# Values product of an attention kernel: one full-width product per key tile, or two column tiles of 64

## What was changed

The values product is split by head: each head's 64 value columns are the weights of a product of their own, over that head's 128 probabilities, and write partitions 0 to 63 or 64 to 127 of bank 5. Each step now fills 128 columns of the bank in place of 256. ScalarE copies all 128 partitions of two steps at once, and VectorE's copy, its signal and the waits on it are gone.

```diff
@@ TensorE, a step of the attention stage
                     if sj % 2 == 0:
-                        fill(5, (a_o, (p, sj + 1)), (d_o, (p, sj + 1)))
+                        fill(5, (a_o, (p, sj + 1)))
                     for jk in range(2):
-                        mm = t.matmul(pb[5][:, (sj % 2) * 256:(sj % 2) * 256 + 256], lhsT=vT[:, nb + jk, a * 128:(a + 1) * 128],
-                                      rhs=pT[sj % 2][:, jk, :, :].rearrange("p a b -> p (a b)"), start=jk == 0, stop=jk == 1)
+                        for e2 in range(2):
+                            lo = a * 128 + e2 * 64
+                            mm = t.matmul(pb[5][64 * e2:64 * e2 + 64, (sj % 2) * 128:(sj % 2 + 1) * 128], lhsT=vT[:, nb + jk, lo:lo + 64],
+                                          rhs=pT[sj % 2][:, jk, e2, :], start=jk == 0, stop=jk == 1, skip_group_check=True)
                     mm.then_inc(mm_o.sem, mm_o.up((p, sj)))
@@ TensorE, ahead of the merge
             t.wait_ge(a_o.sem, a_o.at((p, 63)))
-            t.wait_ge(d_o.sem, d_o.at((p, 63)))
@@ ScalarE
-                    a.activation(out=q[p][0:64, hp_:hp_ + 2, nb * 128:(nb + 1) * 128],
-                                 in_=pb[5][0:64, :].rearrange("p (s e n) -> p s e n", s=2, e=2)[:, :, 0, :], func=AF.Copy).then_inc(
+                    a.activation(out=q[p][:, hp_:hp_ + 2, nb * 128:(nb + 1) * 128],
+                                 in_=pb[5][:, 0:256].rearrange("p (s n) -> p s n", s=2), func=AF.Copy).then_inc(
                         a_o.sem, a_o.up((p, sj)))
@@ VectorE
-                if s_ >= 3 and s_ % 2 == 1:
-                    sj = s_ - 2
-                    nb, hp_ = sj // 8, sj % 8 - 1
-                    v.wait_ge(mm_o.sem, mm_o.at((p, sj)))
-                    v.tensor_copy(out=q[p][64:128, hp_:hp_ + 2, nb * 128:(nb + 1) * 128],
-                                  in_=pb[5][64:128, :].rearrange("p (s e n) -> p s e n", s=2, e=2)[:, :, 1, :]).then_inc(
-                        d_o.sem, d_o.up((p, sj)))
```

More of the change, by code:

```diff
@@ L298, in emit @@
     d_e = sig("d_sink_less_max")
-    d_s, d_pd, d_o, d_g, d_prev = (sig(n) for n in ("d_score", "d_pdiag", "d_o", "d_gate", "d_prev"))
+    d_s, d_pd, d_g, d_prev = (sig(n) for n in ("d_score", "d_pdiag", "d_gate", "d_prev"))
     d_y, d_yc, d_zg, d_zf, d_gl = (sig(n) for n in ("d_y", "d_ycube", "d_zg", "d_zf", "d_glusum"))
```

## What the kernel has to compute

```python
scores = jnp.einsum('bnqhgd,bnkhd->bnhgqk', q, kk).astype(jnp.float32)
scores = scores * (HEAD_DIM ** -0.5) + bias          # 128 queries against 256 banded keys
...
p = jnp.exp(scores - m[..., None])
denom = jnp.sum(p, axis=-1) + jnp.exp(sink - m)
p = (p / denom[..., None]).astype(vv.dtype)
o = jnp.einsum('bnhgqk,bnkhd->bnqhgd', p, vv)        # HEAD_DIM = 64, 16 query heads, 4 key/value heads
...
merged = jax.nn.sigmoid(gate_a) * y_attn + jax.nn.sigmoid(gate_s) * y_ssm
```

## Where the time went without the edit

| | before |
|---|---|
| median time | 3519.91 us |
| profiled execution: its own time, and the span of its slowest core | 3518.48 us, 3516.9 us |
| TensorE busy (products) | 3218.5 us, 92% |
| VectorE busy | 1478.2 us, 42% |
| ScalarE busy | 855.0 us, 24% |
| TensorE busy in the window 2140 to 2400 us (attention, second half) | 256.91 of 260 us |
| VectorE, ScalarE busy in that window | 161.42 us, 146.21 us |
| VectorE's copy of the product (L1821), 64 times | 427 ns median |
| ScalarE's copy of the product (L1149), 64 times | 366 ns median |
| idle of TensorE before the merge's products (L833), both halves | 2.1 us, ended by VectorE's copy |

### Its profile

One profiled execution on the slowest core, in us unless ns is written; L12 is line 12 of the kernel. 1 busy time (PEld: TensorE's weight loads), 2 busy tenths in 40 slices (PEclk: granted clock), 3 DMA queues, 4 the chain that ended last, 5 costly groups with the idle time before them and its releaser, 6 DMA issues.

```text
span 3516.9 us, 50112 instructions; the slowest of 8 cores (3510.6 to 3516.9 us)
## 1 busy us (share of the span) xinstructions
PE 3218.5 (92%) x17740; PEld 1539.5 (44%) x17740; DVE 1478.2 (42%) x3181; ACT 855.0 (24%) x1920; POOL 145.6 (4%) x266
## 2 busy tenths in 40 slices
PE   2545699999999999999999989999999999999997
PEld 1433344444444444444444535454444444444443
DVE  5565636656643222312225457657452212222225
ACT  2323314553023001011015125551141010010111
POOL 1000000000000000000000000000000000000000
PEclk9766799999999999999999999999999999999998
DMA  9746154687976544544444952325525443443442
GB/s 205 174 111 163 49 98 92 117 146 154 182 122 118 96 80 79 117 80 100 96 80 125 222 113 43 73 52 140 109 49 96 73 82 73 75 82 72 78 79 96
DMA packets 47903, 368.58 MB, mean 105 GB/s; under 512 B 5296, under 2 KB 5296, under 8 KB 10032
## 3 DMA queue, kind: packets, MB, share of 16 engines
q0 software_dynamic: 37584, 267.67, 42.7%
q1 hardware_dynamic: 10080, 97.72, 8.2%
HBM read 608.89 MB, written 24.12 MB: 180 GB/s over the span
## 4 chain that ended last, share of the span: by engine, by line
PE 83%; DVE 10%; issue 3%; ACT 2%; DMA 1%; DVEq 0%; ACTq 0%; SPq 0%; POOLq 0%
PE pb L847 54%; PE pb L789 12%; PE pb L543 4%; PE pb L833 3%; PE pb L837 2%; DVE Z L1228 1%; PE pb L624 1%; DMA ring<-w_u 1%; DVE xr L1236 1%; PE pb L561 1%; PE pb L748 1%; PE pb L800 1%; DVE tre L1228 1%; DVE P L1228 1%; PE pb L811 1%
## 5 line engine op out<-in xcount | busy, mean ns | idle before, releaser
L847 PE MATMUL pb<-hh,ring 128*128 128x512 bf16 x4096 | 889.3, 379 | 5.9 <-ACT hh L1166 5.9
L847 PE MATMUL pb<-hid,ring 128*128 128x512 bf16 x4096 | 887.3, 379 | 0.0
L847 PEld LDWEIGHTS pb<-hh,ring 128*128 128x128 bf16 x4096 | 400.3, 98 | 492.6 <-issue 13.5
L847 PEld LDWEIGHTS pb<-hid,ring 128*128 128x128 bf16 x4096 | 400.8, 98 | 482.2 <-issue 1.1
L1236 DVE SCALAR_TENSOR_TENSOR xr<-pb,mod,xr 128x512 f32<-128x512 f32 x320 | 240.3, 751 | 730.9 <-PE pb L847 729.2
L1228 DVE TENSOR_TENSOR hid<-rl 128x512 bf16<-128x512 f32 x256 | 177.3, 692 | 696.0 <-ACT rl L1187 695.8
L789 PE MATMUL pb<-h,ring 128*128 128x512 bf16 x2048 | 466.3, 381 | 0.0
L1187 ACT ACTIVATE rl<-pb 128x512 f32<-128x512 f32 x256 | 152.8, 597 | 1180.3 <-PE pb L847 1180.3
L789 PEld LDWEIGHTS pb<-h,ring 128*128 128x128 bf16 x2048 | 200.0, 98 | 242.6 <-issue 5.3
L543 PE MATMUL pb<-h,ring 128*128 128x512 bf16 x896 | 204.7, 390 | 27.9 <-DVE kz L1669 15.0
L847 PE MATMUL pb<-mg,ring 128*128 128x512 bf16 x1024 | 222.8, 379 | 1.1 <-DVE sqm L1236 1.1
(11 more groups left out here) (291 smaller groups left out, 2368.0 us busy)
## 6 DMA issues: line engine op xcount, KB each, us to landing
ring<-w POOLq DMA_DIRECT2D x128, 1024.0 KB, 8.4
ring_a<-w_ada POOLq DMA_DIRECT2D x48, 1024.0 KB, 12.5
xst<-xp SPq DMA_DIRECT2D x8, 2048.0 KB, 15.1
ring<-w_ga POOLq DMA_DIRECT2D x16, 1024.0 KB, 8.6
ring<-w_gs POOLq DMA_DIRECT2D x16, 1024.0 KB, 8.8
xr<-x SPq DMA_DIRECT2D x8, 2048.0 KB, 16.3
ring<-w_o POOLq DMA_DIRECT2D x16, 1024.0 KB, 11.1
xs<-x SPq DMA_DIRECT2D x16, 1024.0 KB, 5.2
```

Of the source, the lines that this page charges most:

```text
L847: mm = t.matmul(pb[b][:], lhsT=ring[i][:, kc, mc * 128:(mc + 1) * 128], rhs=src[:, kc, cols], start=kc == 0, stop=kc == 15)
```

## Expected

TensorE was taken to set the time in the two attention stages. About 16 us more over the steps, less at some first-stage steps, and perhaps 1 us won at stage ends summed to some 12 us more: 3532 us, between 3506 and 3546.

## On the chip

Change in run time: +0.38%.

The kernel after takes 3529.99 us (median of 22 runs) against 3519.88 us for the kernel before, timed beside it. The ratio is 1.0038, with a 95% interval of 1.0022 to 1.0055, so it is slower by 8 to 19 us.

The account below looks back on a forecast made before the run.

Parts of the forecast that it names:

- TensorE alone sets the time of a step: Two attention stages: TensorE sets the time; a second-stage step's chain holds only its products, the split two taking 0.22 us.
- tiles of 64 columns run two side by side: Values product: four products of 128 columns on two tiles side by side would halve 0.22 us to 0.11 us.
- the ways in and out would cost more than the 0.11 us won: Around the values product: 0.13 us entry and 0.11 us exit make a step 0.35 us in place of 0.22.
- 0.13 and 0.11 us from the state-space products: Existing products on tiles of 32 columns: 0.13 us at the entry, 0.11 us at the exit, in the gate's products behind.
- 0.13 had been forecast: Each attention step: 0.35 us in place of 0.22, so 0.13 us more.
- 16 us over all steps: Both attention stages: 0.13 us more over 2 x 64 steps, about 16 us; some first-stage steps pay less.
- a sum of 12: Whole kernel: steps' loss, less at some first-stage steps, and the gain at stage ends sum to some 12 us more.
- about 1 us would be won at the ends of the stages: Stage ends, where the merge waited 2.1 us in all for VectorE's copy: perhaps 1 us of it is won.
- the copies count for nothing else: VectorE loses 64 copies of about 0.43 us, off the chain except at each stage's end.
- ScalarE's keeps its price: ScalarE's copy: same 256 elements a partition on twice the partitions, its price taken as unchanged.
- The other side: Tiles of 64 columns entered and left without a gap: 0.11 us a step won, 14 us, kernel 3505 us; no separate chance.

## Looking back

### Why the prediction was right, and where it was off

The change made the kernel slower, 3529.99 us against 3519.88, ratio 1.0038 (1.0022 to 1.0055); 3532 us was forecast. The main cause is what TensorE loses when it changes from products on the full width to products on tiles of 64 columns and back: 0.22 to 0.23 us for one way in and out, against 0.11 us that the tiles win. It was shown by the number of changes alone. With the same products taken two steps at a time, so that the tiles are entered half as often, the step fell from 4.45 to 4.335 us and the kernel was level with before (0.9995, 0.9969 to 1.002). With the products in two places of a step, so that they are entered twice, the step was 4.68 us and the kernel took 3560.38 us.

- The prediction said that TensorE alone sets the time of a step. That was right: the sixteen gate products, the transposes and the second score product hold the same times as before, and what the step gained lies in the values product and the score product behind it.
- It said that tiles of 64 columns run two side by side. That was right. Four products started every 27 ns against 57 ns for full-width ones of the same columns, so their columns take 0.11 us instead of 0.22. The Trainium skill, "TensorEngine Tiling (Array Packing)", section "Theoretical Speedup", gives up to 2x for a dimension of at most 64; the 27 ns agree, for the time between entry and exit.
- It said that the ways in and out would cost more than the 0.11 us won. That was right. It took 0.13 and 0.11 us from the state-space products, which change to tiles of 32 columns (its 32 starts of 13 ns make 0.42 us and not 0.43, so those rows give 0.14 at the entry). That tiles of 64 would cost the same was assumed, with no row for it, and it came out: here the two ways are 0.22 to 0.23 us together. Of a step's 0.55 us in the values product and the score product behind it, 0.22 is the score product's own, 0.11 the columns, and 0.22 the ways. The weight load of the first product in each tiling starts only with its product, where others start up to 0.22 us ahead. The same page of the Trainium skill, section "Key Properties", says: "Changing tiling mode (not just tile) drains the TensorE". The trace agrees in that each change leaves a gap, some 0.11 us; whether the engine is empty in it the trace does not show, as the modelled end of the last transposes (2281.49 + 0.39 = 2281.88 us) lies behind the start of the values product (2281.80).
- The net per step was thus 0.11 to 0.12 us, where 0.13 had been forecast, and 16 us over all steps was too much. Nineteen steps of the first half, those with the conditioning's products on tiles of 32 right behind the values product, paid 0.01 us. The other 109 steps make 12 us, and the two stages are 12.3 us longer on core 2 (5.7 and 6.6).
- It added 16 us for the steps, took 1 us off at the ends of the stages and wrote a sum of 12. The other 3 us come off without a figure; nineteen steps at 0.13 us, the conditioning's, would be 2.5 us. That the forecast fell within 2 us of the measured time is in part luck: the step was put 0.01 to 0.02 us too high, the 1 us did not come, and the time of the slowest core rose by 10 us where the mean of the cores rose by 12.
- That about 1 us would be won at the ends of the stages, where the merge waited 2.1 us in all for VectorE's copy, was wrong. After the change the merge waits as long for ScalarE's copy: 1.9 us in all on core 2, 2.6 on core 6. One engine's 0.43 us became another's 0.38, at the same place of a chain that goes through the last transposes and ScalarE's copy of them, and the first product of the merge still starts about half a microsecond after the copy ends.
- It said that the copies count for nothing else and that ScalarE's keeps its price. That was right: 376 ns against 366, on twice the partitions. With both copies on ScalarE and the products left at full width the kernel took 3519.93 us, ratio 1.000 (0.9991 to 1.001). With the tiles kept and the copies shared out again the step stayed at 4.45 us.
- The other side, 3505 us if the tiles could be entered without a gap, did not come. Nor is the loss due to the doubled count of products and loads: four full-width products of half the columns left the step at 4.33 us (ratio 1.0007, 0.998 to 1.0034).

### What to carry to other kernels

Splitting a product into column tiles halves its columns' time but adds a price at each change of tiling, here some 0.11 us each way. With products of 128 columns the split breaks even at eight in a row (0.88 us for the values and score products of two steps, as before) and loses at four. So gather tiled products, or put them beside others of a tiled kind: four ahead of the conditioning's products cost 0.01 us here, and eight ahead of them won 0.10. And an existing tiled product in the old trace, with the chain's time of its group and of the group behind it, prices such a change before it is made: 0.24 us was read from the state-space products, 0.22 to 0.23 us was measured.

### What the runs showed of the hardware that was not expected

Turning the order of four products on two column tiles, from one on each tile in turn to two on one tile and then two on the other, cost 0.01 us and not the 0.05 us that a strict order would cost. In the timeline on core 2, cut at 2278.42 to 2278.43 and at 2278.50 to 2278.51 us, two of the four had started by the first cut, and by the second all four, whose row then spans 0.31 us. The row of the first cut:

```profile
2278.41 0.25 PE L813 MATMUL pb<-pT,vT 128*64 128x128 bf16 x2
```

That is two pairs, as in the kernel after, though in the program both of the first pair are for the same tile. Whether the engine takes a later product ahead or the records give the start otherwise is open.

Also, going from tiles of 64 to tiles of 32 leaves a gap as well: behind the values product the conditioning's eight products hold 0.55 us, whether the values product was full width or tiled. In the kernel after they start 0.24 us after the first of the four (586.21 to 586.45 us on core 2), as the score product does in other steps.
